# ScalarE's denominators half a key block later, uses chunk by chunk, and modulation steps spaced wider

## The diff under test

The reciprocal's place goes from 0.5 to 1.02 of a key block behind the block's last product (which lets the next exponential go ahead of it), and the output's scaling from 1.3 to 1.7. A `use` step, ScalarE's last step of a norm, takes one chunk of channels in place of two, the odd chunk 0.9 of `r2` behind the even one. In section B the modulation steps (`ada`) lie 4.5 main steps apart in place of 3.5, from 8 in place of 7, and the last three come behind the whole of P's attention. The loads of the first two of their pieces are held until `preph` (the halo's preparation) in place of the second rotary step of the keys' second tile. Before such a load GpSimd waits for the K and V copies to be out, as before.

```diff
-            plan += [(at + 0.01, ("den", s, u)), (at + 0.5 * per, ("rec", s, u)), (at + 1.3 * per, ("ao", s, u))]
+            plan += [(at + 0.01, ("den", s, u)), (at + 1.02 * per, ("rec", s, u)), (at + 1.7 * per, ("ao", s, u))]
...
-    plan += [(end + 3 + p * 2 * r2 + 2.2, ("use", key, p)) for p in range(4)]
+    plan += [(end + 3 + c // 2 * 2 * r2 + 2.2 + c % 2 * 0.9 * r2, ("use", key, c)) for c in range(8)]
...
-    adas = [(7 + 3.5 * i, ("ada", 0, 2 + i // 2, i % 2)) for i in range(8)]
+    adas = [(8 + 4.5 * i if i < 5 else 50, ("ada", 0, 2 + i // 2, i % 2)) for i in range(8)]
...
-HOLD = {"ada0_2a": ('rk', 1, 1), "ada0_2b": ('rk', 1, 1)}
+HOLD = {"ada0_2a": ("preph",), "ada0_2b": ("preph",)}
...
-                _, key, p = step
+                _, key, c = step
                 s, stage, t = key
-                for c in (2 * p, 2 * p + 1):
-                    z = z_of(key, c)
-                    q.wait_ge(ln_out, key + (c,))
...
+                z = z_of(key, c)
+                q.wait_ge(ln_out, key + (c,))
...
```

More of the change, by code:

```diff
@@ L827, in act_program @@
             elif kind == "use":
-                _, key, p = step
+                _, key, c = step
                 s, stage, t = key
-                for c in (2 * p, 2 * p + 1):
-                    z = z_of(key, c)
-                    q.wait_ge(ln_out, key + (c,))
[L833 to L842, removed]
+                z = z_of(key, c)
+                q.wait_ge(ln_out, key + (c,))
+                if stage == "cn":
+                    h0 = OWN0[s] + t * 512
+                    act.activation(H[s][:, c, h0:h0 + 512], z, AF.Silu, bias=vcol("cn_b", c), scale=vcol("cn_g", c)).then_inc(*swish_set.on((s, t, c)))
+                elif stage == "mlp1":
+                    act.activation(z, z, AF.Identity, bias=vcol("ln2_b1", c), scale=vcol("ln2_g1", c)).then_inc(*fin_set.on(key + (c,)))
+                else:
+                    stage2, sub = NEXT[stage]
+                    a0, tw = tiles(s, stage)[t]
+                    q.wait_ge(coef_set, ("coef", sub, s))
+                    act.activation(H[s][:, c, a0:a0 + tw], z, AF.Identity, bias=cf(sub, s, 1, c), scale=cf(sub, s, 0, c)).then_inc(*prep_h.on((s, stage2, t, c)))
             elif kind == "glu":
```

## What the kernel has to compute

```python
def modulation(cond, w, b):
    m = (jax.nn.silu(cond) @ w + b)[..., None, :]
    return jnp.split(m, N_MOD, axis=-1)
def post_norm_update(x, sub_out, gate, g, b):
    return layer_norm(DN_ALPHA * x + gate * sub_out, g, b)
...
        hs = modulate(ys, sh1s, sc1s)
...
# attention: keys of the block, its two neighbours and, for S, the cached context, with a sink
    p = jax.nn.softmax(jnp.concatenate([s, _sink_column(sink, s.shape)], axis=-1), axis=-1)[..., :-1]
    o = jnp.einsum('bhgqs,bshd->bqhgd', p.astype(v.dtype), v)
...
        yp = post_norm_update(yp, op, g1p, ln1_g[i], ln1_b[i])
        yp = post_norm_update(yp, sq_relu_mlp(modulate(yp, sh2p, sc2p), *mw), g2p, ln2_g[i], ln2_b[i])
```

## Baseline

| what | value |
|---|---|
| median of 3 runs, lowest, highest | 1679.72, 1659.22, 1715.85 us |
| the profiled execution's own time | 1653.2 us |
| its span, the slowest core | 1651.4 us |
| TensorE (PE) busy | 1486.5 us, 90% |
| ScalarE (ACT) busy | 780.2 us, 47% |
| VectorE (DVE) busy | 702.3 us, 43% |
| TensorE's granted clock from 226 to 300 us | 0.84 of full |
| load of one weight piece, 1024 KB, issue to landing (median of 111) | 9.3 us |

### Profiler output for the unedited kernel

The page is one execution under the profiler, slowest core; times in us unless marked ns, Lnnn a source line. Parts: engine busy times, 40 slices in busy tenths (PEclk is TensorE's granted clock), DMA queues, the critical chain, the costliest instruction groups (busy, mean ns, idle before and its releaser), DMA issues.

```text
span 1651.4 us, 32611 instructions; the slowest of 8 cores (1646.1 to 1651.4 us)
## 1 busy us (share of the span) xinstructions
PE 1486.5 (90%) x12145; PEld 742.2 (45%) x12268; DVE 702.3 (43%) x1257; ACT 780.2 (47%) x1281; POOL 323.0 (20%) x389
## 2 busy tenths in 40 slices
PE   1889886898989999999999999999998999999995
PEld 0434441333334545645555455456444444444443
DVE  0247554433444766420341665431132447622217
ACT  0646446545451557224254384823334356852256
POOL 1047631000000444100101143410010116200001
PEclk9999997999999999999999999999999999999997
DMA  9967740226626337944134243324324434544402
GB/s 177 276 145 131 118 77 1 51 52 111 120 52 156 68 61 125 161 75 78 31 64 90 52 78 56 73 52 85 71 52 79 82 72 78 131 99 77 77 1 102
DMA packets 23735, 146.03 MB, mean 88 GB/s; under 512 B 2464, under 2 KB 5024, under 8 KB 8096
## 3 DMA queue, kind: packets, MB, share of 16 engines
q0 software_dynamic: 16848, 120.99, 40.7%
q1 hardware_dynamic: 6736, 22.97, 4.0%
HBM read 250.25 MB, written 10.49 MB: 158 GB/s over the span
## 4 chain that ended last, share of the span: by engine, by line
PE 75%; ACT 10%; issue 7%; DVE 4%; DMA 3%; POOL 0%; ACTq 0%; DVEq 0%; POOLq 0%
PE ps L672 31%; PE ps L682 21%; PE ps L706 7%; PE ps L728 4%; DMA RING<-W 3%; ACT ARENA L774 2%; PE ps L628 2%; PE ps L696 2%; PE ps L609 2%; PE ps L653 2%; PE ps L599 2%; ACT ps L798 1%; ACT HP L842 1%; PE ps L655 1%; PE ps L694 1%
## 5 line engine op out<-in xcount | busy, mean ns | idle before, releaser
L672 PE MATMUL ps<-ARENA,RING 128*128 128x512 bf16 (+2 forms) x2329 | 469.9, 354 | 10.2 <-issue 5.2
L672 PEld LDWEIGHTS ps<-ARENA,RING 128*128 128x128 bf16 x2368 | 228.0, 98 | 232.6 <-issue 27.1
L1079 POOL DMA_DIRECT2D RING<-W x111 | 61.8, 557 | 990.4 <-PE ps L672 388.9
L682 PE MATMUL ps<-HS,RING 128*128 128x352 bf16 (+1 forms) x1268 | 237.1, 341 | 10.1 <-ACT ARENA L800 3.5
L682 PE MATMUL ps<-HP,RING 128*128 128x512 bf16 x986 | 232.7, 384 | 8.6 <-issue 2.9
L1004 DVE SCALAR_TENSOR_TENSOR ARENA<-ps,COEF,ARENA 128x352 f32<-128x352 f32 (+2 forms) x208 | 129.0, 631 | 239.0 <-PE ps L672 238.9
L798 ACT ACTIVATE ps<-ps,VEC 128x512 f32<-128x512 f32 (+1 forms) x224 | 134.5, 601 | 187.1 <-PE ps L682 185.0
L1004 DVE SCALAR_TENSOR_TENSOR RP<-ps,COEF,RP 128x512 f32<-128x512 f32 x160 | 119.2, 749 | 164.3 <-PE ps L672 162.6
L682 PEld LDWEIGHTS ps<-HS,RING 128*128 128x128 bf16 x1280 | 122.6, 98 | 115.1 <-issue 17.3
L774 ACT ACTIVATE ARENA<-ps 128x1024 bf16<-128x1024 f32 (+1 forms) x132 | 119.4, 905 | 84.0 <-PE ps L628 83.5
L682 PEld LDWEIGHTS ps<-HP,RING 128*128 128x128 bf16 x1024 | 96.3, 98 | 125.8 <-issue 20.9
(11 more groups left out here) (108 smaller groups left out, 1609.5 us busy)
## 6 DMA issues: line engine op xcount, KB each, us to landing
RING<-W POOLq DMA_DIRECT2D x111, 1024.0 KB, 9.3
ARENA<-xT SPq DMA_DIRECT2D x3, 1408.0 KB, 16.4
ARENA<-xS SPq DMA_DIRECT2D x1, 4224.0 KB, 22.0
yP<-RP SPq DMA_DIRECT2D x8, 512.0 KB, 5.5
RP<-xP SPq DMA_DIRECT2D x1, 2048.0 KB, 17.0
RP<-xP POOLq DMA_DIRECT2D x1, 2048.0 KB, 47.1
ARENA<-xH SPq DMA_DIRECT2D x1, 2048.0 KB, 24.6
yS<-ARENA SPq DMA_DIRECT2D x4, 512.0 KB, 2.7
```

What stands on the lines that cost most here:

```text
L672: i = pe.matmul(ps[:, b, 0:tw], slot[:, kc, m % 4 * 128:(m % 4 + 1) * 128], src[:, kc, c0:c0 + tw], start=kc == 0, stop=kc == 7)
L682: i = pe.matmul(ps[:, b, 0:tw], slot[:, kc, m % 4 * 128:(m % 4 + 1) * 128], H[s][:, kc, a0:a0 + tw], start=kc == 0, stop=kc == 7)
```

## Measured

Faster: a run takes 0.92% less time than it did.

The changed kernel took 1642.64 us (median of 4 runs, 1638.22 to 1647.48) beside 1669.72 for the kernel before in the same comparison; the ratio is 0.9908, with a 95% interval of 0.989 to 0.9927. That is a gain of about 15 us. Some executions are slowed by a lower granted clock on one die or both; medians can hold such executions, as 1669.72 does, while the ratios compare the others alone. The profiled execution took 1647.48 us, the longest of its four, beside 1653.2 before, so the traces show less than the whole gain.

What follows compares the result with a forecast made beforehand. TensorE was taken to bound the kernel (busy 90% of the span). Minus 9, plus 6 and minus 16 made about minus 19 from 1653 to 1680 us: 1646 us, likely between 1624 and 1678.

Steps and rivals of the forecast that it cites:

- the main term: S's attention: with the exponential ahead of the reciprocal and uses single, about half of TensorE's 33.5 us wait back, minus 16.
- The two smaller terms: Section B: minus 9 for the first modulation piece, plus 6 at the end of P's attention.
- Uses single: S's attention: one chunk per use step, named with the exponential going ahead as together giving minus 16 us.
- The first modulation piece: Section B: its load lands in time under the new hold; minus 8 us, and 1 to 2 more for lower-clock matmuls.
- The late weights of P's output projection: End of P's attention: new wait of about 8 us, some 4 net of the wait filled, plus 2 of clock.
- The other side, 1675 us: Strongest opposite case: projection weights and next piece land 18 us late, later reciprocals hold output banks early in S's attention.

## Review

### Why the prediction was right

The prediction was a gain of about 19 us, 1646 us in all; the kernel took 1642.64 us, a ratio of 0.9908, which is a gain of about 15 us. The direction, the range and the main term held. The two smaller terms, both in section B, had the wrong sum, and that the time lies only 3.4 us from the forecast is partly luck: the sum was taken from about the middle of 1653 to 1680 us, while most executions of the kernel before took 1654 to 1660 us. From there the same sum gives about 1638.

- **The main cause, as predicted: ScalarE's order in S's attention.** TensorE waited 33.5 us there for exponentials, because ScalarE took the reciprocal of a finished unit, denominator wait included, before the next exponential. The prediction gave half of those waits back, 16 us. With the reciprocal and its scaling moved alone, the kernel took 1641.0 us beside 1657.3 (ratio 0.9895), the wait fell to 17.0 us, and the stretch of S's attention from 319.9 to 302.0 us. With the reciprocal moved nearly as far, but still ahead of the exponential, the kernel took 1656.4 us beside 1657.5 and the wait stayed at 31.8 us. So it is the order against the exponential, not lateness. The place of the scaling behind it does not matter: left where it was, the kernel took 1643.3 us beside 1657.5.
- **The size of that term.** In the changed kernel the waits fell by 17.8 us, to 15.7, and the stretch by 19.9 us. The prediction had no term for the clock there: TensorE was busy 3.5 us less with the same products, at a granted clock of 0.96 of full in place of 0.95.
- **"Uses single" as part of that gain: wrong.** The prediction named them in one breath with the exponential. Alone they gave 1659.1 us beside 1657.3, no gain: 1.7 us less in S's attention, and 3.7 us more in the rest of the kernel, where the norms' sums began to wait for GpSimd (0.5 us before, 7.9 us with them). The prediction put that loss at nothing; the rest is 5.1 us longer in the changed kernel's trace.
- **The first modulation piece: the wait went, the gain was smaller.** The prediction took off the 7.8 us in which TensorE stood for this piece, and 1 to 2 us of lower clock behind it. The wait went; it had been 5.0 to 7.8 us on the eight cores, and the prediction read the largest. What it left out is that GpSimd, which also does part of the rotary steps, now has to see the V copy landed before it issues the load and goes on, so that its rotary work starts later. TensorE waited 5.5 us for rotary steps on this core (3.1 and 2.4), 3.7 to 6.9 us on the eight, the more the later GpSimd was; what is left of these waits where it was least late is not explained. Nothing came back of the clock: before, the granted clock was 0.62 of full from 115.4 to 120.0 us, behind the stop, and now it is 0.74 from 111.5 to 118.0 us, behind one of the rotary waits; TensorE's busy time in section B is 80.3 us beside 80.5. With the modulation steps at their old places and the new hold of the loads kept, section B took 88.4 us beside 93.3 before: 4.9 us in place of the 9 that were forecast.
- **The late weights of P's output projection: right in kind, too mild in sum.** The prediction read from the order of the ring's slots that the first weights would come about 8 us late; TensorE waited 8.8 us (6.0 to 8.8 on the eight cores). The step that failed was that the three late modulation steps fill the 4.0 us wait for the last attention result. The third of them waited 3.0 us itself, for VectorE to empty the first one's bank, and VectorE stood ahead of that at the scaling of that same attention result. So the old wait was mostly renamed, and the new one came on top: about 8 us net in place of 4. The 2 us for the clock did not show: the projection's first 49 products took 11.9 us of TensorE beside 11.7 before, as there was a stop ahead of them then too. Putting only the modulation steps back took the ratio from 0.9908 to 0.9863.
- **The sum.** For section B the prediction had minus 9 and plus 6; measured, B went from 93.3 to 98.0 us. For S's attention it had minus 16; measured, minus 19.9. For the rest it had nothing; measured, plus 5.1. These misses partly cancel, which is why the total came closer than its terms. The three stretches add to minus 10 in the one execution that was profiled, the longest of the changed kernel's four; the 15 us are those of the times.
- **The other side, 1675 us, did not come.** It had the second piece of the projection's weights land one load behind the first, 18 us late in all, and the later reciprocals hold the output banks. The second piece was issued with the first and no wait for it showed. Products did wait 2.3 us once for an output bank, on every core.

The parts taken alone have ratios of 0.9895 (reciprocal and scaling), 1.001 (uses) and 1.001 (modulation places and hold); their product is 0.9915, beside 0.9908 for the whole, so nothing is left for a joint effect that these runs could show.

### What to carry to other kernels

On an engine that walks one list in order, a step that waits for a long round trip through other engines belongs behind the next piece of work that the bottleneck engine is waiting for; look at what stands ahead of that piece, waits and work alike. When steps are respaced in a kernel whose buffers are handed out in order of last use, follow which transfer each freed buffer starts: here three late steps put the load of the next weights so far back that TensorE waited 8.8 us for them. A step meant to fill a wait must not need an engine that is itself held by that wait.

### What the runs showed of the hardware that was not expected

GpSimd stood 9.3 us in the changed kernel, and 10.2 us in it with the old modulation places, for the landing of the V copy (1024 KB, issued right behind the K copy of the same size), and the rotary work behind that wait in GpSimd's list stood with it. Most of that time it would have idled anyway: 9.9 us before, for VectorE. The price is seen at TensorE, and it differs by core in one execution: 3.7 us of rotary waits where GpSimd's loads went out about 2 us after the section's first product, 6.9 us where they went out 5.5 us after it.

TensorE's lost time for the exponential hardly shrank when ScalarE's idle time was filled with other work: with the wait ahead of the logarithm down from 25.3 to 17.7 us, TensorE's wait stayed at 31.8 of 33.5 us.
